# The query's last weight splits moved from the first expert search to the first dot products

## The diff under test

The first stage's search runs through without a low half in between. The eight low halves that were left are written one behind each of the first eight dot products of the first stage. Nothing else is altered, no other engine's program among it.

```diff
                 for _ in search(0, 0):
-                    los(min(done + 1, len(SPLITS)))
-                los(len(SPLITS))
+                    pass
 
                 for stage, (t, c) in enumerate(STAGES):
...
                                                accum_out=dots[:, t, SPAN * c + r:SPAN * c + r + 1]
                                                ).then_inc(S["free_v"], 1)
+                        if stage == 0:
+                            los(min(done + 1, len(SPLITS)))
                         if r % 2:
                             flush()
                     flush().then_inc(S["dotted"], 1)
```

## What the kernel has to compute

```python
def peer_ffn(h, w_query, sub_keys, expert_u, expert_v):
    ...
    q = (t @ w_query).reshape(T, PEER_HEADS, 2, PEER_HALF)
    s = jnp.einsum('thpd,pnd->thpn', q, sub_keys).astype(jnp.float32)
    top_s, top_i = lax.top_k(s, PEER_TOPK)
    ...
    best_s, best_pos = lax.top_k(cand_s, PEER_TOPK)
    experts = jnp.take_along_axis(cand_i, best_pos, axis=-1).reshape(T, PEER_HEADS * PEER_TOPK)
    gates = jax.nn.softmax(best_s, axis=-1).reshape(T, PEER_HEADS * PEER_TOPK)
    ...
        act = jax.nn.gelu(jnp.einsum('td,ted->te', tb, expert_u[eb]).astype(jnp.float32), approximate=False)
        return jnp.einsum('te,ted->td', (gb * act).astype(tb.dtype), expert_v[eb])
```

## The kernel as it stood

| | before |
|---|---|
| time, median of 3 runs (lowest, highest) | 3079.12 us (3074.6, 3094.37) |
| the profiled execution: its time, its span | 3089.59 us, 3087.8 us |
| busy TensorE, VectorE, ScalarE, GpSimd | 74%, 63%, 26%, 35% of the span |
| mean granted TensorE clock | 0.869 |
| HBM read | 794.64 MB, 258 GB/s over the span |

### Its profile

One profiled execution on the slowest core, in us unless ns is written; L12 is line 12 of the kernel. 1 busy time (PEld: TensorE's weight loads), 2 busy tenths in 40 slices (PEclk: granted clock), 3 DMA queues, 4 the chain that ended last, 5 costly groups with the idle time before them and its releaser, 6 DMA issues.

```text
span 3087.8 us, 31968 instructions
## 1 busy us (share of the span) xinstructions
PE 2284.6 (74%) x10871; PEld 1561.8 (51%) x10871; DVE 1959.3 (63%) x3942; ACT 792.2 (26%) x1449; POOL 1079.8 (35%) x1105
## 2 busy tenths in 40 slices
PE   6999799998979989984555655558988444455555
PEld 3555678986559978873222222227888121122222
DVE  2342656765437756467787777756557787777774
ACT  1141333432323335432101111115443111101111
POOL 2000000100000000006777777760001777777774
PEclk9999899998979999997777877779999677777777
DMA  8342577562314533337999999994334999999997
GB/s 247 108 171 77 189 278 269 195 208 97 116 55 164 191 129 110 110 137 286 408 406 407 403 406 406 401 376 168 130 115 137 350 407 367 401 408 405 400 403 306
DMA packets 263393, 798.60 MB, mean 259 GB/s; under 512 B 20809, under 2 KB 23065, under 8 KB 263232
## 3 DMA queue, kind: packets, MB, share of 16 engines
q0 software_dynamic: 151552, 543.74, 45.8%
q1 hardware_dynamic: 110736, 250.62, 22.8%
q10 hardware_dynamic: 944, 2.21, 0.2%
HBM read 794.64 MB, written 1.84 MB: 258 GB/s over the span
## 4 chain that ended last, share of the span: by engine, by line
PE 59%; POOL 15%; DVE 9%; issue 7%; DMA 5%; ACT 3%; DVEq 1%; ACTq 0%; POOLq 0%
PE bank L1144 15%; POOL big L594 10%; PE bank L651 9%; PE bank L879 8%; PE bank L896 8%; PE bank L943 7%; POOL ring L594 5%; PE bank L962 3%; DVE ring L2029 2%; DVE xn L2029 2%; DMA big<-in_expert_u,picks 1%; PE bank L671 1%; PE bank L792 1%; DMA ring<-in_w_ff 1%; DVEq L1480 1%
## 5 line engine op out<-in xcount | busy, mean ns | idle before, releaser
L1144 PE MATMUL bank<-big,hT 128*128 128x512 f32 x1104 | 505.5, 619 | 477.7 <-ACT hT L1469 477.7
L1144 PEld LDWEIGHTS bank<-big,hT 128*128 128x128 f32 x1104 | 218.9, 200 | 762.0 <-issue 761.7
L594 POOL DMA_INDIRECT big<-in_expert_u,picks x336 | 346.6, 1032 | 671.7 <-DVE picks L2009 563.7
L594 POOL DMA_INDIRECT big<-in_expert_v,picks x368 | 365.0, 992 | 112.2 <-issue 106.7
L1750 DVE TENSOR_TENSOR w_lo<-ring,w_hi 128x1024 fp32r<-128x1024 f32 x192 | 233.3, 1222 | 148.2 <-ACT w_hi L1314 147.0
L1144 PE MATMUL bank<-ring,hT 128*128 128x512 f32 x432 | 197.5, 615 | 160.7 <-ACT hT L1469 160.7
L1314 ACT ACTIVATE w_hi<-ring 128x1024 fp32r<-128x1024 f32 x192 | 201.4, 1059 | 323.1 <-PE bank L879 133.1
L651 PE MATMUL bank<-ring,hT 128*128 128x512 f32 (+1 forms) x608 | 237.9, 552 | 7.9 <-DVE hT L1564 4.5
L2059 DVE SCALAR_TENSOR_TENSOR xn<-big,dots,xn 128x1024 f32<-128x1024 f32 x92 | 118.4, 1287 | 191.0 <-DMA big<-in_expert_v,picks 190.6
L879 PE MATMUL bank<-h_hi,w_hi 128*128 128x256 f32 x768 | 221.1, 288 | 15.5 <-DVE w_lo L1750 15.5
L2029 DVE CUSTOM_DVE_ANT_0 xn<-big,gate 128x1024 f32<-128x1024 f32 x168 | 206.0, 1226 | 39.2 <-DMA big<-in_expert_u,picks 20.5
(11 more groups left out here) (297 smaller groups left out, 4891.7 us busy)
## 6 DMA issues: line engine op xcount, KB each, us to landing
ring<-in_w_ff SPq DMA_DIRECT2D x48, 2048.0 KB, 8.4
ring<-in_w_in SPq DMA_DIRECT2D x26, 2048.0 KB, 7.9
ring<-in_w_mod SPq DMA_DIRECT2D x24, 2048.0 KB, 12.1
ring<-in_w_query SPq DMA_DIRECT2D x8, 2048.0 KB, 8.0
ring<-in_w_out SPq DMA_DIRECT2D x6, 2048.0 KB, 8.0
big<-in_expert_v,picks POOLq DMA_INDIRECT x368, 6.6
big<-in_expert_u,picks POOLq DMA_INDIRECT x336, 6.5
ring<-in_w_diff_o SPq DMA_DIRECT2D x2, 2048.0 KB, 8.4
```

Of the source, the lines that this page charges most:

```text
L594: pool.indirect_dma_start(out=expert[slot_of[g]], out_offset=None, in_=tables[value], in_offset=bass.IndirectOffsetOnAxis(ap=picks[:, t, k ...
L1144: last = nc.tensor.matmul(outs[half][:, :], diag[:, (freed_p[g] - 1) % NP, :], expert[slot_of[g]][:, half * CH:(half + 1) * CH], start=Fal ...
```

## On the chip

The kernel now needs 1.2% more time.

| | before | after |
|---|---|---|
| median time | 3089.38 us (6 runs) | 3119.52 us (6 runs) |
| lowest, highest | 3074.6, 3094.37 us | 3113.83, 3128.14 us |
| ratio, 95% interval | | 1.0115 [1.0092, 1.0138] |
| profiled execution: time, span | 3089.59, 3087.8 us | 3119.89, 3118.1 us |
| busy TensorE, VectorE, ScalarE, GpSimd | 74, 63, 26, 35% | 74, 63, 25, 34% |

The kernel became slower by 1.15%, which is 35 us of 3089; the plain difference of the medians is 30 us. Three more runs of the kernel before were timed beside the change, so its median now stands 10 us above the 3079.12 us of the first three.

What follows compares the result with a forecast made beforehand. The prediction took the ninth gather, waiting on TensorE's last scores, to set the end: 15.7 us idle and about 2 us of low clock, taken as 17 us a layer, about +34 us for two layers, gave 3113 us, range 3100 to 3124.

Steps and rivals of the forecast that it cites:

- the restart of TensorE at the low clock: Query projection, after the idle spell: granted clock 0.56 for 4 us, as seen after 8 us idle, costing about 2 us more.
- The idle time in front of it: TensorE before the third query chunk's quarter: it stands idle 15.7 us until the late low half is done at 1400.6.
- 17 us a layer: Ninth gather of expert rows: it moves by 17 us, to about 1432, and the saturated stream with it.
- the ninth gather, not the first, sets the end: Expert lookups: the ninth gather waits for the last scores' eviction at 1415.49 us; from there gathers run without slack.
- TensorE's missing half is the cause: Third query chunk: its first subtraction comes only behind the first dot product, at 1400.6 us instead of 1380.6, so TensorE idles.
- The interval from the start of the picks to the first dot product: VectorE, end of the first search: 6.1 us as before, so the first dot product starts near 1398.1 us.
- the 6.1 us of the five subtractions: First search on VectorE: without five subtractions of 1.23 us, the picks come at about 1392.1 us instead of 1398.2.
- TensorE then sets the pace and nothing is caught up: Query projection after the gap: dot product plus subtraction take about 2.5 us a row, just under a quarter's 2.88 us.
- the earlier eight rows give nothing back: First eight gathers: their coming earlier gains nothing, since the rows had landed before the ninth was issued anyway.
- the saturated stream passes the delay on whole: Gathers from the ninth on: DMA engines are full, share 1.02 at 404 GB/s, so the stream moves with the ninth gather.
- The sum of +34 us: Whole kernel: the ninth gather's delay of 17 us, over two layers, makes about +34 us.
- The way to the other side: Gather stream: delay partly absorbed as values start with more rows; 7 us lost a layer, 3093 us; within 1% had 0.33.

## Looking back

### Why the prediction was right in direction and cause, and where its terms missed

The main cause of the slowdown: TensorE had to wait for the first low half of the third query chunk (the remainder that VectorE computes for each quarter of a weight), because VectorE now wrote it only behind the first dot product. TensorE stood idle for 14.96 us and restarted at half the clock. That delayed the last evicted scores, and with them the ninth gather of expert rows, which waits for them, by 17.9 us in the first layer and 18.2 in the second, 36.1 us together. The time rose by 1.15% [0.92, 1.38], about 35 us of 3089, to a median of 3119.52 us.

The step of the prediction that failed is a size in its sum, not the mechanism: the restart of TensorE at the low clock, said to cost about 2 us, cost 2.93. The idle time in front of it, said to be 15.7 us, was 14.96. These two errors, 0.9 too low and 0.7 too high, nearly cancel, and that the sum came so near is luck to that extent. The prediction also took 17 us a layer where its two terms add up to 17.7, so 34 us for two layers where they give 35.4.

- **That the ninth gather, not the first, sets the end: right.** With the picks 5.7 us earlier and the low halves late, the time rose. With the low halves written by the otherwise idle GpSimd, the ninth gather stayed 39.32 us after the start of the search in both layers, though the first gather started 3.3 us later than before; its time was 1.0037 [0.9999, 1.0076] of that before, so a loss of some us is neither shown nor ruled out there.
- **That TensorE's missing half is the cause, not VectorE's added work between the dot products: right.** With eight unread subtractions of the same size behind the dot products, the time stayed at 1.0002 [0.9962, 1.0041]. With the whole search kept but all eight halves ahead of the dot products, so that none stood between them, the kernel was 0.80% [0.45, 1.16] slower: in the first layer TensorE idled 8.92 us, the first quarter was 2.47 us longer, and the gather was 11.39 us later, which is exactly their sum.
- **The idle time, said to be 15.7 us: too high by 0.7.** The interval from the start of the picks to the first dot product was taken over from the trace before as 6.1 us; it was 5.2 (1392.43 to 1397.62), mostly because the first row landed 4.1 us after its issue instead of 5.0. Against that, the picks came only 5.7 us earlier, not the 6.1 us of the five subtractions.
- **The restart at the low clock, said to cost about 2 us: too low by 0.9.** It was taken from a stretch of 4 us at 0.56 in which TensorE was partly idle anyway. A dense quarter at 0.50 took 5.49 us instead of 2.88, 2.6 us more, and the score matmuls behind it 0.3 more. Idle time and clock give 14.96 + 2.61 + 0.32 = 17.9 us; in the second layer 15.34 us of idling and the clock make up the 18.2. The page "TensorE: Matmul & The Clock Gate" of the Trainium skill (Part 1) has the clock in two states, 1.2 GHz after idling and 2.4 GHz after sustained work; the granted clock of 0.50 in this quarter and of 1.00 from 1410 us on agrees.
- **That TensorE then sets the pace and nothing is caught up: right.** The next 96 matmuls took 11.52 us, as they had (11.51).
- **That the earlier eight rows give nothing back: borne out, but its reason was a little off.** The rows were said to have landed before the ninth was issued. In the trace before, the ninth was issued at 1415.49 us, and the DMA engines still moved 115 GB/s from 1415.75 to 1416.00; they stood empty only from 1416.50 on. With the whole search and the halves in one block behind it, the picks came 5.7 us earlier too, and the kernel still lost about 25 us [14, 36] for 23.1 us of delay at the ninth gathers.
- **That the saturated stream passes the delay on whole: in line with the times, blurred in one execution.** The change lost 35 us [28, 43] for 36.1 us of delay. From one stage's activation to the next it takes 82.5 to 83.7 us in most stages of both kernels. But the 24 gathers from the ninth on took 34.2 us in the first layer and 39.3 in the second before, and 38.2 and 33.5 after, and one stage of the profiled execution before took 88.4 us, 5.1 more than after. These differences turn 36.1 us into 36.1 + 4.0 - 5.8 - 5.1 = 29.2, near the 30.3 us by which the two spans differ.
- **The sum of +34 us** lies between the plain difference of the medians, 30 us, and the 35 us of the ratio. The forecast time of 3113 us is below the measured 3119.52 us mainly because it was added to 3079.12 us, and the kernel before, run again beside the change, had a median of 3089.38. The measured time is inside the range of 3100 to 3124 us. That more than 1% would be lost isn't settled, as the interval of the ratio begins at 0.92%.
- **The way to the other side, that the stream would absorb most of the delay:** it didn't happen. Two layers lost 36 us at the ninth gather, and the time kept about 35 of it.

### What to carry to other kernels

When work is moved in one engine's program order, look up each consumer of what is moved to the back, and when it asks for it: the low half that VectorE put off by 19 us was wanted by TensorE 5.6 us after its old start. An earlier start of a stream is worth nothing while a later item of the same stream waits for another chain, so find the item with the last door before shortening the way to the first one. Price idle time on TensorE with its restart: with only the last three halves behind dot products, 3.64 us of idling cost 6.62 in one layer and 3.06 us cost 4.82 in the other.

### What the runs showed of the hardware that was not expected

- **The clock fell after gaps of 3.64 and 3.06 us.** With the last three low halves behind the dot products, the granted clock was 0.91 over the gap and 0.50 in the 3.7 us behind it, and the three quarters took 2.98 us more. In the second layer of that kernel the gap was 3.06 us: the granted clock was 1.00 over the gap and 0.52 in the 3.27 us behind it, and the three quarters took 1.76 us more.
- **VectorE is held up beside GpSimd's arithmetic, by operation.** With the eight low halves written by GpSimd, its subtractions took 2.38 to 2.68 us for 128x1024 floats, against VectorE's 1.23. VectorE's four multiplications of 128x256 beside them took 3.65 us instead of 1.43, and the conversion of the picks 2.27 instead of 0.18, whereas four MAX8 took 0.87 as ever. The whole search won 0.9 us from losing its five subtractions, instead of 5.7. The longer operations look like waits for the end of GpSimd's subtraction and not like a slower pace:

```profile
1386.87 2.41 POOL L579 TENSOR_TENSOR q_lo<-ring,q_hi 128x1024 fp32r<-128x1024 f32 x1 [0.27 <-ACT q_hi L1344]
...
1403.07 2.40 POOL L579 TENSOR_TENSOR q_lo<-ring,q_hi 128x1024 fp32r<-128x1024 f32 x1 [0.20 <-ACT q_hi L1344]
```

```profile
1387.65 1.68 DVE L1981 CAST ring<-ring 128x64 f32<-128x64 uint32 x1
...
1395.31 0.19 DVE L1995 CAST ring<-ring 128x64 f32<-128x64 uint32 x1
...
1403.24 2.27 DVE L2017 CAST picks<-ring 128x32 uint32<-128x32 f32 x1
```

  The two long conversions end at 1389.33 and 1405.51 us, the two subtractions beside them at 1389.28 and 1405.47; the conversion at 1395.31, while GpSimd was idle, took 0.19 us. The "GPSIMD Engine Reference" of the Trainium skill (Specifications) says that GpSimd's SBUF interfaces are shared with VectorE, with contention for two-input and two-port instructions; the one-input MAX8 that stayed the same and the two-input multiplications that didn't agree with it. The conversions have one input, and whether they ran in a two-port mode no run here shows.
- **The same 24 gathers differ in speed from one trace to the next,** 34.2 to 39.6 us in the first layer and 33.5 to 39.3 in the second, over all six kernels. From the ninth gather on GpSimd's program is the same in all six. Each kernel has one trace, so what part the kernel has in this isn't shown.
